# Gate and up projections of two FFN blocks by Strassen's method

**Profile.** The page is one execution under the profiler, slowest core; times in us unless marked ns, Lnnn a source line. Parts: engine busy times, 40 slices in busy tenths (PEclk is TensorE's granted clock), DMA queues, the critical chain, the costliest instruction groups (busy, mean ns, idle before and its releaser), DMA issues.

```text
span 1924.0 us, 26779 instructions
## 1 busy us (share of the span) xinstructions
PE 1890.1 (98%) x10729; PEld 1527.6 (79%) x10729; DVE 999.1 (52%) x1418; ACT 740.1 (38%) x1111; POOL 179.1 (9%) x215
## 2 busy tenths in 40 slices
PE   9999999999999999999999999999999999999998
PEld 7875788888888777788888888777878778888887
DVE  5456453434325686553343434749563566656523
ACT  4247432222224575542222323554342454333322
POOL 1001210000001100010000000303551100000001
PEclk9999999999999999999999999999999999999999
DMA  6310133232322202123223232321120223232321
GB/s 201 105 44 1 50 99 98 87 109 87 105 92 80 72 23 66 45 91 105 91 87 109 88 109 87 100 88 44 24 67 25 88 77 109 87 108 89 107 90 66
DMA packets 137795, 158.74 MB, mean 83 GB/s; under 512 B 15976, under 2 KB 125552, under 8 KB 137712
## 3 DMA queue, kind: packets, MB, share of 16 engines
q1 hardware_dynamic: 136272, 155.01, 25.2%
q0 software_dynamic: 1440, 2.58, 0.5%
HBM read 153.89 MB, written 3.68 MB: 82 GB/s over the span
## 4 chain that ended last, share of the span: by engine, by line
PE 90%; DVE 6%; ACT 2%; issue 1%; DMA 0%; SPq 0%; POOL 0%; ACTq 0%; DVEq 0%
PE bank L2893 35%; PE bank L2926 16%; PE bank L2425 13%; PE bank L2450 3%; PE bank L2980 2%; PE bank L2569 2%; PE bank L2944 2%; PE bank L2839 1%; PE bank L2872 1%; PE bank L2597 1%; PE bank L2688 1%; PE bank L2584 1%; PE bank L2511 1%; PE bank L2541 1%; DVE XL L1589 1%
## 5 line engine op out<-in xcount | busy, mean ns | idle before, releaser
L2893 PE MATMUL bank<-XH,w_hi 128*128 128x512 f32 x992 | 386.8, 390 | 0.7 <-DVE arena L1889 0.7
L2893 PE MATMUL bank<-XL,w_hi 128*128 128x512 f32 x992 | 386.0, 389 | 0.0
L2893 PE MATMUL bank<-XH,w_lo 128*128 128x512 f32 x992 | 385.9, 389 | 0.0
L2893 PEld LDWEIGHTS bank<-XH,w_hi 128*128 128x128 f32 x992 | 186.2, 188 | 39.9 <-DVE arena L1889 0.9
L2893 PEld LDWEIGHTS bank<-XL,w_hi 128*128 128x128 f32 x992 | 186.2, 188 | 39.1 <-issue 0.5
L2893 PEld LDWEIGHTS bank<-XH,w_lo 128*128 128x128 f32 x992 | 186.2, 188 | 38.8
L2425 PE MATMUL bank<-XH,w_hi 128*128 128x512 f32 x448 | 178.7, 399 | 2.5 <-DVE w_lo L1582 2.4
L2425 PE MATMUL bank<-XH,w_lo 128*128 128x512 f32 x448 | 175.3, 391 | 0.0
L2425 PE MATMUL bank<-XL,w_hi 128*128 128x512 f32 x448 | 175.1, 391 | 0.0
L1582 DVE TENSOR_TENSOR w_lo<-w_raw,w_hi 128x2048 fp32r<-128x2048 f32 (+5 forms) x67 | 116.4, 1757 | 93.9 <-ACT w_hi L1036 93.5
L1936 DVE TENSOR_TENSOR w_lo<-w_raw,w_hi 128x2048 fp32r<-128x2048 f32 x24 | 55.0, 2292 | 174.2 <-ACT w_hi L1347 174.2
(11 more groups left out here) (459 smaller groups left out, 3336.1 us busy)
## 6 DMA issues: line engine op xcount, KB each, us to landing
w_raw<-in_ffn_w_gate SPq DMA_DIRECT2D x22, 1024.0 KB, 5.3
w_raw<-in_ffn_w_up SPq DMA_DIRECT2D x22, 1024.0 KB, 5.3
w_raw<-in_ffn_w_down SPq DMA_DIRECT2D x22, 1024.0 KB, 4.9
w_raw<-in_w_up SPq DMA_DIRECT2D x22, 1024.0 KB, 5.1
w_raw<-in_w_in SPq DMA_DIRECT2D x13, 1024.0 KB, 5.3
w_raw<-in_w_down SPq DMA_DIRECT2D x11, 1024.0 KB, 5.0
w_raw<-in_even_w_in SPq DMA_DIRECT2D x8, 1024.0 KB, 5.3
w_raw<-in_even_w_out SPq DMA_DIRECT2D x4, 1024.0 KB, 5.3
```

The costliest lines, as they stand in the source:

```text
L2893: m = pe.matmul(bank[b][:, :], w[:, k, P * c:P * (c + 1)], x[:, k, :], start=(k == 0 and j == 0), stop=(k == KT - 1 and j == 2))
```

**Old kernel.**

| | before |
|---|---|
| time, median of 3 runs (lowest to highest) | 1926.42 us (1923.03 to 1926.71) |
| span of the profiled execution | 1924.0 us |
| TensorE busy, matmuls | 1890.1 us (98%) |
| VectorE busy | 999.1 us (52%) |
| ScalarE busy | 740.1 us (38%) |
| GpSimd busy | 179.1 us (9%) |
| chain of waits that ended last | PE 90%, DVE 6%, ACT 2% |
| of it gate and up projections of all FFNs (line 2893) | 35% |
| TensorE's granted clock, mean | 0.995 |
| window 300 to 400 us (inside FFN 0): busy PE / DVE / ACT / POOL | 100.00 / 38.89 / 22.53 / 0.00 us |

**Computes.**

```python
def swiglu(h, w_gate, w_up, w_down):
    return (jax.nn.silu(h @ w_gate) * (h @ w_up)) @ w_down

h = rmsnorm(x, ffn_norm[layer])
x = x + swiglu(h, ffn_w_gate[layer], ffn_w_up[layer], ffn_w_down[layer])
```

**Change tried.** In FFN 0 and FFN 1 the first gate unit and the first up unit stay as they were. Each of the other 20 units of an FFN (weights of 1024 x 256, activations 1024 x 512) is cut 2 x 2 and computed with seven block products in place of eight, in the form of Winograd. A block product is 4 x 3 matmuls of 128x256, so a unit has 84 matmuls of 128x256 in place of 48 of 128x512. Four sums of activation blocks (T1 to T4) are made and split once for each FFN. Four sums of weight blocks (s1 to s4) are made for each unit, s1 and s3 on VectorE, s2 and s4 on GpSimd, and seven blocks (a11, a12, a22, s1 to s4) are each split by ScalarE and VectorE, 128x512 at a time. Results build up in three banks for gate and three for up: ScalarE copies four partial results of 128x256 out, VectorE adds or subtracts for the other three quarters, and GpSimd now multiplies by rstd. The order of PE's products, with the products of the unit before that are put off (s4-, a22-), is in PE_ROUND. Loads of these units are made in two halves. FFN 2 keeps its code; the order of the banks in the first down product of FFN 0 and 1 follows the banks that come free.

```diff
...
+SU = HT - 2
+RING = {"a11": 0, "s4": 1, "a12": 2, "s2": 3, "a22": 4, "s1": 5, "s3": 6}
+ST_R, ST_T, ST_S = (0, 7), (1, 4), (6, 5)
+PE_ROUND = ("a11", "s4-", "a12", "s2", "a22-", "s1", "s3")
+ACT_ROUND = ("s1", "m1", "s3", "c12-", "a11+", "s4", "n2", "a12+", "nv", "s2+")
+DVE_ROUND = ("c22-", "s2", "s1", "s3", "c11", "a11+", "sum1+", "sum3+", "c21-", "s4", "a12+")
+POOL_ROUND = ("scaled1-", "s2+", "scaled2-", "s4+")
+
...
+        def ring(s, b):
+            at = ring_at(s, RING[b])
+            return [blocks_of(w.rearrange("p a n -> p (a n)")[:, at:at + 512]) for w in (w_hi, w_lo)]
...
+        def scaled_x(k, h):
+            return hid[:, 4 + 4 * k:8 + 4 * k, 256 * h:256 * (h + 1)]
+
+        t_source = {1: hid_pair(12), 2: hid_pair(14), 3: hid_pair(16), 4: hid_pair(18)}
+        t_parts = {j: under_arena[:, fin_at + 2048 * (j - 1):fin_at + 2048 * j].rearrange("p (e k n) -> p e k n", e=2, k=4)
+                   for j in (1, 2, 3)}
+        t_parts[4] = XHL[:, :, 0:4, 256:512]
...
+                def second_sum(p, r, first=False):
+                    pool.wait_ge(*by_dve("sum1+", r))
+                    if not first:
+                        pool.wait_ge(*by_pool("s4+", r - 1))
+                    pool.tensor_tensor(st_source(s, p, "s2"), st_source(s, p, "s1"), raw_quarter(s, p, "a11"),
+                                       ALU.add).then_inc(st_pool, step("s2+", r))
+
+                def fourth_sum(p, r):
+                    pool.wait_ge(*by_pool("s2+", r))
+                    pool.tensor_tensor(st_source(s, p, "s4"), st_source(s, p, "s2"), raw_quarter(s, p, "a12"),
+                                       ALU.add).then_inc(st_pool, step("s4+", r))
+
+                def scaled_first(p, r):
+                    x = (gp, ut)[p][:, 0, :]
+                    pool.wait_ge(*by_dve("c11", r - 1))
+                    pool.wait_ge(*by_act("c12-", r))
+                    pool.tensor_tensor(x, x, rstd, ALU.mult).then_inc(st_pool, step("scaled1-", r))
+
+                def scaled_second(p, r):
+                    x = (gp, ut)[p][:, 1, :]
+                    pool.wait_ge(*by_dve("c21-", r))
+                    pool.tensor_tensor(x, x, rstd, ALU.mult).then_inc(st_pool, step("scaled2-", r))
+
+                def unit(i, p, first=False, last=False):
+                    r = st_round(s, i, p)
+                    if not first:
+                        scaled_first(1 - p, r)
+                    if not last:
+                        second_sum(1 - p, r)
+                    if not first:
+                        scaled_second(1 - p, r)
+                    if not last:
+                        pool.wait_ge(*by_dve("s4", r))
+                        fourth_sum(1 - p, r)
+
+                pool.wait_ge(*by_act("m1", r0))
+                pool.tensor_tensor(t_source[3], scaled_x(0, 1), scaled_x(1, 1), ALU.subtract)\
+                    .then_inc(st_pool, step("scaled1-", r0))
+                second_sum(0, r0, first=True)
+                pool.tensor_tensor(t_source[4], scaled_x(1, 0), t_source[2], ALU.subtract)\
+                    .then_inc(st_pool, step("scaled2-", r0))
+                fourth_sum(0, r0)
+                unit(1, 0, first=True)
+                unit(1, 1)
+                with pool.Fori(2, HT // 2 - 1) as i:
+                    unit(i, 0)
+                    unit(i, 1)
+                at[0] = st_round(s, HT // 2 - 1, 0) * len(POOL_ROUND)
+                unit(HT // 2 - 1, 0)
+                unit(HT // 2 - 1, 1, last=True)
...
+                def t_high(j, event, r):
+                    act.activation(t_parts[j][:, 0, :, :], t_source[j], ACT.Copy,
+                                   scale=(-1.0 if j == 2 else 1.0)).then_inc(st_act, step(event, r))
+
+                def high(b, p, to=None):
+                    to = to or ring(s, b)
+                    return act.activation(to[0], st_source(s, p, b), ACT.Copy)
...
+                def unit(i, p, first=False, last=False):
+                    r = st_round(s, i, p)
+                    after = (i, 1) if p == 0 else (i + 1, 0)
+                    early = isinstance(i, int) and i == 1
+
+                    ring_free("s1", r - 1, first)
+                    act.wait_ge(*by_dve("sum1+", r - 1))
+                    high("s1", p).then_inc(st_act, step("s1", r))
+
+                    act.wait_ge(*by_pe("a11", r))
+                    if not first:
+                        act.wait_ge(*by_dve("c11", r - 1))
+                    act.activation(m1, bank[ST_R[p]][:, 0:256], ACT.Copy).then_inc(st_act, step("m1", r))
+
+                    ring_free("s3", r - 1, first)
+                    act.wait_ge(*by_dve("sum3+", r - 1))
+                    high("s3", p).then_inc(st_act, step("s3", r))
+
+                    if p == 0 and not first:
+                        silu(1, i - 1, r - 1)
+                    if first:
+                        act.wait_ge(*by_pool("scaled2-", r0))
+                        t_high(4, "c12-", r)
+                    else:
+                        if p == 0:
+                            act.wait_ge(hid_done, i * 2 + (h0 - 3))
+                        quarter_out(1 - p, r)
+                    if not last:
+                        ring_free("a11", r, False)
+                        first_half(*after)
+                        high("a11", 1 - p).then_inc(st_act, step("a11+", r))
+
+                    if first:
+                        ring_free("s4", r, True)
+                    elif not last:
+                        act.wait_ge(*by_pe("s4-", r))
+                    else:
+                        act.wait_ge(*by_pe("s2", r))
+                    act.wait_ge(*by_pool("s4+", r - 1))
+                    high("s4", p, late_ring() if last else None).then_inc(st_act, step("s4", r))
+
+                    act.wait_ge(*by_pe("s2", r))
+                    if not early:
+                        act.wait_ge(*by_dve("c21-", r - 1))
+                    act.activation(n2[p], bank[ST_R[p]][:, 0:256], ACT.Copy).then_inc(st_act, step("n2", r))
+
+                    if not last:
+                        ring_free("a12", r, False)
+                        second_half(*after)
+                        high("a12", 1 - p).then_inc(st_act, step("a12+", r))
+                    if p == 1:
+                        silu(0, i, r)
+                    if first:
+                        ring_free("a22", r, True)
+                    else:
+                        act.wait_ge(*by_pe("a22-", r))
+                    high("a22", p).then_inc(w_hi_ready, 1)
+
+                    act.wait_ge(*by_pe("s1", r))
+                    if not first:
+                        act.wait_ge(*by_dve("c22-", r))
+                    act.activation(nv, bank[ST_R[p]][:, 0:256], ACT.Copy).then_inc(st_act, step("nv", r))
+
+                    if not last:
+                        ring_free("s2", r, False)
+                        act.wait_ge(*by_pool("s2+", r))
+                        high("s2", 1 - p).then_inc(st_act, step("s2+", r))
+
+                act.wait_ge(w_loaded[(u0 + 1) % 2], 16 * ((u0 + 1) // 2 + 1))
+                act.wait_ge(*read_of[u0 - 1])
+                act.activation(w_hi[:, (u0 + 1) % 2, :], w_raw[:, (u0 + 1) % 2, :], ACT.Copy).then_inc(w_hi_ready, 1)
+                for k in range(KT):
+                    m = act.activation(hid[:, 4 + k, :], X[:, k, :], ACT.Copy, scale=gain_of(s, k))
+                    if k == 3:
...
+                for c in range(2):
+                    act.wait_ge(g_out, gu_base[s] + c + 1)
+                    if f:
+                        act.wait_ge(hid_done, h0)
+                    act.activation(sg[:, c, :], gp[:, c, :], ACT.Silu).then_inc(silu_done, 1)
+                act.wait_ge(*by_pool("s2+", r0))
+                high("s2", 0).then_inc(st_act, step("s2+", r0))
+                unit(1, 0, first=True)
+                unit(1, 1)
+                with act.Fori(2, HT // 2 - 1) as i:
+                    unit(i, 0)
+                    unit(i, 1)
+                at[0] = st_round(s, HT // 2 - 1, 0) * len(ACT_ROUND)
+                act.wait_ge(hid_done, h0 + 2)
+                ffn_hidden_split(s, u0, 0)
+                unit(HT // 2 - 1, 0)
+                unit(HT // 2 - 1, 1, last=True)
...
+                def low(b, p, to=None):
+                    hi, lo = to or ring(s, b)
+                    return dve.tensor_tensor(lo, st_source(s, p, b), hi.bitcast(F32), ALU.subtract)
+
+                def sums(i, p, r, first=False):
+                    if not first:
+                        dve.wait_ge(*by_dve("s3", r))
+                    dve.wait_ge(w_loaded[st_slot(s, p)], i * 16 + 16 * ((u0 + p) // 2 + 1))
+                    dve.wait_ge(half_loaded[p], i * 16 + (16 * (10 * f) + 16))
+                    dve.tensor_tensor(st_source(s, p, "s1"), raw_quarter(s, p, "a21"), raw_quarter(s, p, "a22"),
+                                      ALU.add).then_inc(st_dve, step("sum1+", r))
```

(214 more changed lines are left out.)

234 lines of the change are left out of this document (194 added, 40 removed).

**Effect.** Run time went up by 0.56%.

| | time, median | ratio to before (95% interval) |
|---|---|---|
| before | 1925.2 us (4 runs) | 1 |
| as changed | 1935.69 us (1935.25 to 1937.0, 4 runs) | 1.0056 [1.0042, 1.0071] |

The changed kernel is slower by 0.56%, 10.5 us. The prediction was 23 us faster.

A forecast was written before the change was run, and what follows sets the result against it. The prediction took TensorE to set the time where the change acts: 1926.4 - 33 (shorter units) + 4 (VectorE's need showing) + 6 (idle TensorE in the FFNs) = 1903 us, with a range of 1892 to 1930 us.

The forecast's parts named there:

- The first step: TensorE in FFN 0 and 1: 84 short matmuls make a unit 10.06 us, not 10.88 us; 33 us saved over 40 units.
- about 7 us of work of its own: VectorE, each round of 10.06 us: ten instructions of 128x512 and three of half the size take about 7 us.
- 8.6 to 11 us: VectorE's need a round, once the loss to GpSimd's four instructions of 128x512 is added to its own work.
- I expect most of it to fit: VectorE's need mostly fits, as blocks are split a round ahead; some 0.1 us a round shows on TensorE, 4 us in all.
- forecast 0.4 to 1.0 us: Time VectorE was forecast to lose for each GpSimd instruction of 128x512 in a round.
- the lower bound: Low end, 0.4 us: in the old trace VectorE's instruction with both inputs in SBUF grew from 0.75 to 1.19 us.
- The 6 us: Idle TensorE from making and splitting T1 to T4 and draining the last products: about 3 us in each FFN.
- The way to the other side: VectorE loses the full 1.0 us per GpSimd instruction, plus ScalarE waits: rounds of 11.3 us, about 1949 us; slower given 0.19.

**Why the prediction was wrong.**

The main cause of the slower time: GpSimd's four instructions of 128x512 in each unit (two sums of weight blocks, two products with rstd) slow VectorE's instructions that read both inputs from SBUF, and VectorE, with no idle time left, holds TensorE back. With those four instructions cut to 8 columns, the rest of their work left out, the time was 1894.8 us in place of 1935.7 us; with all four done by VectorE itself, and nothing left out, it was 1896.24 us, 0.9852 [0.9835, 0.9868] of before.

- The first step was that a unit falls from 10.88 to 10.06 us on TensorE, 33 us over 40 units. That was right as long as nothing holds TensorE up. With GpSimd's part cut to 8 columns, 20 units took 201.1 us in each FFN, 10.05 us a unit, against 217.6 us before, 33 us in all. So the algorithm does save what its columns promise, less what a matmul of 128x256 costs above half of one of 128x512 (0.120 against 0.113 us).
- That VectorE has about 7 us of work of its own in a unit was right: 7.4 us in that same run. It was also right that VectorE needs 8.6 to 11 us with GpSimd beside it: it took 10.9 us, all of it busy in FFN 0.
- The step that failed is the next one, "I expect most of it to fit": that VectorE's 8.6 to 11 us would go into a unit of 10.06 us with 0.1 us left to show on TensorE, 4 us in all. Measured, VectorE loses (10.9 - 7.4) / 4 = 0.87 us to each GpSimd instruction, near the top of the forecast 0.4 to 1.0 us. From 0.66 us on (7.4 + 4 x 0.66 = 10.05) nothing can fit any more, since splitting a unit ahead evens out a late engine but not one that is too slow. VectorE was busy for 100.00 of 100 us, and TensorE lost 0.85 us a unit and not 0.1 us: the whole gain of 0.82 us. The 0.44 us growth of one instruction in the trace of before, the lower bound, came from a stretch in which every second VectorE instruction read a bank and kept its 0.67 to 0.68 us, while in the new loop ten of thirteen have both inputs in SBUF. The trace of before also has a stretch in which VectorE's instructions all have both inputs in SBUF; VectorE's rows first, then GpSimd's:

```profile
1318.62 0.69 DVE L2302 TENSOR_TENSOR arena<-arena 128x512 f32<-128x512 f32 x1
1319.35 1.66 DVE L2303 TENSOR_TENSOR arena<-arena 128x512 f32<-128x512 f32 x1
```

```profile
1318.67 1.80 POOL L950 TENSOR_TENSOR arena<-arena 128x512 f32<-128x512 f32 x1 [1.92 <-DVE arena L2299]
```

  With both inputs in SBUF the second VectorE instruction took 0.97 us longer than the first, which had started before GpSimd's; this fits the loss measured after the change far better.
- The 6 us for making the four sums of activation blocks (T1 to T4) and for draining the last products were too many. With GpSimd's instructions cut to 8 columns the profiled span fell by 30.6 us out of 33 us, which leaves 2.4 us for both FFNs; by the medians (1924.15 to 1894.8 us) it is 3.7 us.
- The way to the other side was named: rounds of 11.3 us through a loss of 1.0 us for each GpSimd instruction and waits for ScalarE on top, and 1949 us. With the start and the end of each FFN a unit took 11.1 us, and 1935.7 us is what came; the waits for ScalarE hardly added, as VectorE had no idle time in the middle of FFN 0. This case was given 0.19. With VectorE's own 7 us and 0.97 us for each of four instructions from the rows above it would have been the likeliest: 10.9 us against TensorE's 10.06 us.

The Trainium skill (SBUF — State Buffer, section "Who interferes with whom") says that a VectorE instruction with two SBUF inputs contends with a GpSimd instruction that reads SBUF, and that one with at most one SBUF input, outside VectorE's 2-port modes, does not. The Trainium skill (SBUF — State Buffer, section "SBUF: two separate sides") calls the ports that the two engines share an exclusive lock, held for a whole instruction by whoever starts first. The trace agrees with taking turns: from 343.8 to 348.6 us of the changed kernel GpSimd works without a pause, and in these 4.8 us three low parts and three GpSimd instructions come to their end. It does not show a whole GpSimd instruction lost each time: three low parts alone take 1.8 us, so 1.0 us is lost for each there, and 0.87 us on the mean of the loop, where such an instruction takes GpSimd 1.30 us alone.

The Trainium skill (GPSIMD Engine Reference, section "Engine selection") sends elementwise work to VectorE and calls GpSimd about half as fast for two inputs. The trace of before agrees: such an instruction of 128x512 took GpSimd 1.30 us alone, and VectorE starts one every 0.6 us. By the runs VectorE even lost more to a GpSimd instruction (0.87 us) than the same work costs it (with all four moved it was busy for 9.67 us a unit, 0.56 us more for each).

**What to carry to other kernels.**

In these runs work on GpSimd was free only where VectorE idled or read a bank meanwhile. Before a share of a full VectorE's work goes over, compare what VectorE loses to one GpSimd instruction (0.87 us here) with what the instruction costs on VectorE (0.56 to 0.6 us): where the loss is larger, the "help" makes VectorE slower, and the work is better left on VectorE. When a forecast gives an engine a need of 8.6 to 11 us against a limit of 10.1 us, the forecast is undecided until that price is pinned to the mix of instructions in the new loop, and splitting ahead can't make up for an engine that is too slow on the mean.

**What the runs showed of the hardware.**

- The harm goes both ways. In the kernel with the two sums on VectorE, GpSimd's products with rstd took 2196 ns on the mean from 320 to 420 us, and single ones 3.48 us, where such a size takes 1.30 us alone.
- A VectorE instruction that GpSimd's start falls into keeps its length (in the changed kernel the sum at 342.84 us took 0.68 us, GpSimd began at 343.08 us); the next ones with both inputs in SBUF grow.
- Matmuls of 128x256 start 0.118 to 0.120 us apart, those of 128x512 0.227 us; halving the columns saves 47%.
- TensorE's clock fell behind its longer gaps. In the changed kernel four slices of 10 us inside the two FFNs have a granted clock of 0.83 or 0.84, a third of them at 1.2 GHz, and each holds the end of a gap of 1.9 to 3.1 us, as here:

```profile
925.99 0.39 PE L3301 MATMUL bank<-under_arena,w_lo 128*128 128x256 f32 x1 [1.92 <-DVE w_lo L2208]
```

```profile
920.00:930.00 10.00, 8.08 (x55) 7.87 (x55) 9.88 (x12) 4.30 (x10) 4.66 (x4) 0.84 0.35 105
```

  Not every gap has one: behind the 1.94 us before 992.20 us it stayed at 1.00. With all four instructions on VectorE, where no gap was longer than about 1.0 us, it was 1.00 in both FFNs' windows. VectorE was still busy for 9.88 of the 10 us above, so what the lower clock itself cost is not shown.
